# Expert rows by way of DRAM: a scattered input, stored outputs and an indirect fetch in a two-layer decoder trunk

## What was changed

The tokens' normalised rows are scattered to DRAM by indirect DMA, each to the places of its two items, after the places were zeroed early in the kernel. Each item from 1 on loads its 128 rows and TensorE transposes them (`turn_rows`); item 0 is gathered as before. Outputs of items 0 to 6 are copied to `y_row`, stored by GpSimd's queue, and in item 7 fetched back per token by four indirect DMAs, which VectorE weighs and adds to the stream. Item 7 (and any item of overflow) still goes back by matmuls, with a zero-one matrix as one part (`back`) and the weight put on the output; that is two matmuls in place of three.

```diff
+            def load_rows(i):
+                sp.wait_ge(s_sent, 16 * 2 * TB)
+                sp.wait_ge(s_ga, i * 2)
+                sp.dma_start(x_row, h_rows[bass.ds(i * P, P), :]).then_inc(s_xrow, 16)
...
+                if following is not None:
+                    load_rows(following)
+                for q in range(RAW):
+                    at = (turns - 1) * RAW + q
+                    fill(MOE_U0 + q, moe_unit(i, at - RAW + 1), w_moe[e, at])
...
+            pool.wait_ge(s_blank, 16 * (ITEMS * P // ZERO_ROWS))
+            pool.wait_ge(s_hnorm, 1)
+            for c in range(2):
+                for t in range(TB):
+                    pool.indirect_dma_start(out=h_rows, out_offset=bass.IndirectOffsetOnAxis(ap=row_to[:, c, t:t + 1], axis=0),
+                                            in_=h_tok[:, t, :], in_offset=None).then_inc(s_sent, 16)
+            for i in range(SENT):
+                pool.wait_ge(s_yrow, 2 * i + 2)
+                pool.dma_start(y_rows[i * P:(i + 1) * P, :], y_row).then_inc(s_kept, 16)
+                pool.wait_ge(s_kept, 16 * (i + 1))
+                pool.sem_inc(s_yfree, 1)
+            for c in range(2):
+                for t in range(TB):
+                    pool.indirect_dma_start(out=r_row[2 * c + t], out_offset=None, in_=y_rows,
+                                            in_offset=bass.IndirectOffsetOnAxis(ap=row_from[:, c, t:t + 1], axis=0)).then_inc(s_back, 16)
...
+            def turn_rows(i):
+                pe.wait_ge(s_xrow, i * 16)
+                for b in range(2):
+                    for j in range(4):
+                        d = 4 * b + j
+                        last = pe.transpose(bank[4 + b][:, j * P:(j + 1) * P], x_row[:, d * P:(d + 1) * P], ident[:])
+                    last.then_inc(s_ga, 1)
...
-                        product(bank[4 + 2 * ch + t][:], back_hi[:, t * P:(t + 1) * P], back_lo[:, t * P:(t + 1) * P],
-                                y_hi[:, ch * COL:(ch + 1) * COL], y_lo[:, ch * COL:(ch + 1) * COL],
-                                True, True).then_inc(s_cmb, 1)
-
-            head(0)
-            with pe.Fori(0, N_EXP - 1) as i:
-                middle(i)
-                pe.wait_ge(s_bkl, i + 1)
+                        to, rows = bank[4 + 2 * ch + t][:], back[:, t * P:(t + 1) * P]
+                        pe.matmul(to, rows, y_hi[:, ch * COL:(ch + 1) * COL], start=True, stop=False)
+                        pe.matmul(to, rows, y_lo[:, ch * COL:(ch + 1) * COL], start=False, stop=True).then_inc(s_cmb, 1)
+
+            gather(0)
+            first_group(0, 0)
+            with pe.Fori(0, SENT) as i:
+                middle(i, sent=True)
                 act_transpose(1, 1, ff0(i + 1))
-                gather(i + 1)
+                turn_rows(i + 1)
                 last_down(i)
                 first_group(i + 1, ITEM_UNITS)
-                combine(i)
+                pe.wait_ge(s_yrow, i * 2 + 2)
...
+            def keep_output(i):
+                act.wait_ge(s_used, moe_unit(i, ITEM_UNITS))
+                act.wait_ge(s_yfree, i + 1)
+                for ch in range(2):
+                    act.copy(y_row[:, ch * COL:(ch + 1) * COL], bank[2 + ch][:]).then_inc(s_yrow, 1)
...
-            with dve.Fori(0, N_EXP - 1) as i:
-                middle(i, has_next=True)
+            with dve.Fori(0, SENT) as i:
+                middle(i, sent=True)
                 split_at(i, ITEM_UNITS)
                 split_act(1, 1, ff0(i + 1))
                 split_at(i, ITEM_UNITS + 1)
                 split_gathered(i + 1)
-                split_output(i)
                 split_at(i, ITEM_UNITS + 2)
                 turn(lambda j: split_at(i, ITEM_UNITS + j), 0, 0, 1, ff0(i + 1))
-                add_output(i)
-            middle(N_EXP - 1)
+            dve.sem_inc(s_xs, 4 * SENT)
+            weigh_picked(SENT)
+            middle(SENT)
+            dve.wait_ge(s_back, 16 * 2 * TB)
+            for c in range(2):
+                for t in range(TB):
+                    last = dve.scalar_tensor_tensor(out=xs[:, t, :], in0=r_row[2 * c + t], scalar=r_back_w[:, c, t:t + 1],
+                                                    in1=xs[:, t, :], op0=ALU.mult, op1=ALU.add)
+                link(last)
             split_act(1, 1, ff0(N_EXP))
             split_output(N_EXP - 1)
             add_output(N_EXP - 1)
```

More of the change, by code:

```diff
@@ L54 @@
 TAIL = ITEM_UNITS - 4
+SENT = N_EXP - 1
+ZERO_ROWS = 64
 QKT_BLOCKS = QK_LEN // (2 * DH)
@@ L130, in sem @@
             return ctx.enter_context(nc.semaphore(name))
+        h_rows = nc.dram_tensor("h_rows", (ITEMS * P, D), F32, kind="Internal").ap()
+        y_rows = nc.dram_tensor("y_rows", (SENT * P, D), F32, kind="Internal").ap()
         bank = [ctx.enter_context(nc.psum_tensor(f"bank{i}", [P, COL], F32)) for i in range(8)]
@@ L169, in bass_trunk @@
         pick = aT_hi[:, 1, FG:2 * FG].rearrange("p (t c) -> p t c", t=TB)
-        back_hi = sb("back_hi", [P, T], F32R)
-        back_lo = sb("back_lo", [P, T], F32R)
+        back = sb("back", [P, T], F32R)
+        slot_w = sb("slot_w", [P, 1])
         y_hi = aT_hi[:, :, :].rearrange("p n c -> p (n c)")
@@ L189, in bass_trunk @@
         item_slot, item_w = table(TB, ITEMS), table(TB, ITEMS)
+        r_isover, r_dest, r_first_w, r_second_w = (table(TB, N_EXP) for _ in range(4))
+        r_shift = table(N_EXP)
+        r_to, r_back_w = table(2, TB), table(2, TB)
+        x_row, y_row = flat[:, 4 * D:5 * D], flat[:, 5 * D:6 * D]
+        kT_flat = kT[:, :, :].rearrange("p s t -> p (s t)")
+        r_row = [kT_flat[:, 0:D], kT_flat[:, D:2 * D], kT_flat[:, 2 * D:3 * D], flat[:, 3 * D:4 * D]]
+        zeros = kT[DH:P, :, :].rearrange("p (s two) t -> p s two t", two=2)[:, 0:4, 0, :]
         meta = sb("meta", [1, 4], I32)
+        row_to = sb("row_to", [P, 2, TB], I32)
+        row_from = sb("row_from", [P, 2, TB], I32)
         ident = sb("ident", [P, P])
@@ L276, in bass_trunk @@
         s_dh = sem("s_dh")
+        s_blank = sem("s_blank")
+        s_hnorm = sem("s_hnorm")
+        s_sent = sem("s_sent")
+        s_xrow = sem("s_xrow")
+        s_yrow = sem("s_yrow")
+        s_kept = sem("s_kept")
+        s_yfree = sem("s_yfree")
+        s_back = sem("s_back")
         s_dve = sem("s_dve")
@@ L343, in _, with item_stream @@
                 fill(u, u - RAW + 1 if u >= RAW else None, w_dense[u])
+                if u == RAW:
+                    sp.wait_ge(s_zero, 2)
+                if RAW <= u < RAW + ITEMS * P // ZERO_ROWS:
+                    r = (u - RAW) * ZERO_ROWS
+                    sp.dma_start(h_rows[r:r + ZERO_ROWS, :].rearrange("p (s t) -> p s t", s=4), zeros).then_inc(s_blank, 16)
                 if u == 0:
                     load_x(1)
-            def item_stream(i, e):
-                with sp.Fori(0, ITEM_UNITS // RAW) as turn:
+            def load_rows(i):
+                sp.wait_ge(s_sent, 16 * 2 * TB)
+                sp.wait_ge(s_ga, i * 2)
+                sp.dma_start(x_row, h_rows[bass.ds(i * P, P), :]).then_inc(s_xrow, 16)
+            def item_stream(i, e, following=None):
+                turns = ITEM_UNITS // RAW
+                with sp.Fori(0, turns - 1) as turn:
                     for q in range(RAW):
                         fill(MOE_U0 + q, turn * RAW + moe_unit(i, q - RAW + 1), w_moe[e, turn * RAW + q])
-            with sp.Fori(0, N_EXP) as e:
-                item_stream(e, e)
+                if following is not None:
[3 more added lines that the diff above has]
+                    fill(MOE_U0 + q, moe_unit(i, at - RAW + 1), w_moe[e, at])
+            item_stream(0, 0, 1)
+            with sp.Fori(1, SENT) as e:
+                item_stream(e, e, e + 1)
+            item_stream(SENT, SENT)
             sp.wait_ge(s_meta, 1)
@@ L359, in _ @@
                     e = sp.value_load(meta[0:1, bass.ds(i - (N_EXP - 1), 1)], min_val=0, max_val=N_EXP - 1)
+                    load_rows(i)
                     item_stream(i, e)
@@ L372, in row @@
                 return a.rearrange("(o c) -> o c", o=1).broadcast_to([P, n])
+            for done, n in ((s_yfree, 1), (s_pickw, SENT), (s_bk, SENT), (s_bkh, SENT), (s_bkl, SENT),
+                            (s_yh, 2 * SENT), (s_yl, 2 * SENT), (s_cmb, 4 * SENT)):
+                pool.sem_inc(done, n)
             pool.memset(kT[DH:P, :, :].rearrange("p (s two) t -> p s two t", two=2)[:, :, 0, :], 0.0).then_inc(s_zero, 1)
@@ L419, in _ @@
             pool.tensor_copy(meta[:], r_meta[0:1, :]).then_inc(s_meta, 1)
+            link(pool.tensor_tensor(r_shift, r_cum, c_expert, ALU.subtract))
+            link(pool.tensor_scalar(r_shift, r_shift, float(N_EXP - 2), float(P), ALU.add, ALU.mult))
+            link(pool.tensor_scalar(r_isover, r_rank, float(P), None, ALU.is_gt))
+            link(pool.tensor_tensor(r_isover, r_isover, over(r_shift, TB), ALU.mult))
+            link(pool.tensor_scalar(r_hot, c_expert, float(P), -1.0, ALU.mult, ALU.add))
```

(67 more changed lines are left out.)

## The program it belongs to

```python
# two layers: three token mixers, gates, then a channel mixer; T=256 tokens, D=1024, 8 experts, top 2, expert width 3584
for layer in range(DEPTH):
    ...
    h = rms_norm(x, norm_ffn[layer])
    idx = layer // 2
    if layer % 2 == 0:
        x = x + swiglu(h, w_ff_gate[idx], w_ff_up[idx], w_ff_down[idx])
    else:
        x = x + moe_swiglu(h, w_router[idx], w_moe_gate[idx], w_moe_up[idx], w_moe_down[idx])
return rms_norm(x, norm_final)

def moe_swiglu(h, w_router, w_gate, w_up, w_down):
    logits = jnp.einsum('btd,de->bte', h, w_router, preferred_element_type=jnp.float32)
    top_val, top_idx = lax.top_k(logits, TOP_K)
    top_w = jax.nn.softmax(top_val, axis=-1)
    combine = jnp.sum(jax.nn.one_hot(top_idx, N_EXPERTS, dtype=jnp.float32)
                      * top_w[..., None], axis=-2).astype(h.dtype)
    out = jnp.zeros_like(h)
    for e in range(N_EXPERTS):
        out = out + combine[..., e:e + 1] * swiglu(h, w_gate[e], w_up[e], w_down[e])
    return out
```

## Baseline

| what | before |
|---|---|
| median of three runs | 1632.66 us (1632.24 to 1636.29) |
| profiled execution, its span | 1635.88 us, 1633.9 us |
| PE busy | 1606.2 us (98%) |
| DVE, ACT, POOL busy | 1261.5 (77%), 1063.4 (65%), 35.1 us (2%) |
| chain that ended last | PE 95%, DVE 3%, ACT 1%, issue 1% |
| HBM read, written | 452.75 MB, 1.05 MB |

### Its profile

How to read it: one execution, slowest core, us unless ns; L and a number is a source line. 1 busy time by engine, 2 the same in 40 slices (tenths; PEclk the granted TensorE clock), 3 DMA queues, 4 the chain that set the end, 5 groups by cost and what they waited for, 6 DMA issues and landing times.

```text
span 1633.9 us, 21702 instructions
## 1 busy us (share of the span) xinstructions
PE 1606.2 (98%) x7565; PEld 1331.2 (81%) x7565; DVE 1261.5 (77%) x1240; ACT 1063.4 (65%) x1114; POOL 35.1 (2%) x56
## 2 busy tenths in 40 slices
PE   8999999999999999999999999999999999999997
PEld 6888788887888877888888888888888888888885
DVE  5664765545655587888888888988888888898986
ACT  5566554444666655776776776776776776776775
POOL 0000000000000006000000000000000000000000
PEclk9999999999999998999999999999999999999999
DMA  9542455454543444998998998998998998998993
GB/s 349 181 148 110 154 186 202 180 187 159 195 181 129 147 168 182 374 372 311 378 371 314 369 372 314 371 372 314 369 378 310 373 371 329 355 371 333 354 372 118
DMA packets 65049, 454.38 MB, mean 278 GB/s; under 512 B 8384, under 2 KB 8640, under 8 KB 10096
## 3 DMA queue, kind: packets, MB, share of 16 engines
q1 hardware_dynamic: 64656, 452.57, 73.0%
q0 software_dynamic: 352, 1.25, 0.2%
HBM read 452.75 MB, written 1.05 MB: 278 GB/s over the span
## 4 chain that ended last, share of the span: by engine, by line
PE 95%; DVE 3%; ACT 1%; issue 1%; DMA 0%; DVEq 0%; SPq 0%; ACTq 0%
PE bank L426 29%; PE bank L428 29%; PE bank L427 29%; PE bank L635 2%; PE bank L506 1%; PE bank L528 1%; PE bank L743 1%; PE bank L742 1%; PE bank L456 1%; PE bank L516 1%; DVE gates L1233 0%; ACT w_hi L814 0%; PE bank L476 0%; PE bank L490 0%; DVE w_lo L1128 0%
## 5 line engine op out<-in xcount | busy, mean ns | idle before, releaser
L1128 DVE TENSOR_TENSOR w_lo<-raw_ring,w_hi 128x2048 fp32r<-128x2048 f32 x429 | 982.4, 2292 | 214.0 <-ACT w_hi L814 203.6
L814 ACT CAST w_hi<-raw_ring 128x2048 fp32r<-128x2048 f32 x429 | 819.4, 1912 | 132.8 <-PE bank L428 129.9
L426 PE MATMUL bank<-w_hi,xg_hi 128*128 128x512 f32 x896 | 360.4, 402 | 0.0
L428 PE MATMUL bank<-w_hi,xg_lo 128*128 128x512 f32 x896 | 351.1, 392 | 0.0
L427 PE MATMUL bank<-w_lo,xg_hi 128*128 128x512 f32 x896 | 349.7, 390 | 0.0
L426 PE MATMUL bank<-w_hi,t_hi 128*128 128x512 f32 x656 | 263.4, 402 | 3.2 <-DVE t_lo L1156 1.8
L428 PE MATMUL bank<-w_hi,t_lo 128*128 128x512 f32 x656 | 255.9, 390 | 0.0
L427 PE MATMUL bank<-w_lo,t_hi 128*128 128x512 f32 x656 | 255.6, 390 | 0.0
L426 PE MATMUL bank<-w_hi,aT_hi 128*128 128x512 f32 x536 | 210.2, 392 | 0.9 <-DVE aT_lo L1314 0.9
L428 PE MATMUL bank<-w_hi,aT_lo 128*128 128x512 f32 x536 | 208.9, 390 | 0.0
L427 PE MATMUL bank<-w_lo,aT_hi 128*128 128x512 f32 x536 | 208.6, 389 | 0.0
(11 more groups left out here) (168 smaller groups left out, 1018.3 us busy)
## 6 DMA issues: line engine op xcount, KB each, us to landing
raw_ring<-in_w_moe SPq DMA_DIRECT2D x336, 1024.0 KB, 4.8
raw_ring<-in_w_dense SPq DMA_DIRECT2D x93, 1024.0 KB, 4.8
xs<-in_x SPq DMA_DIRECT2D x2, 512.0 KB, 6.0
out<-work SPq DMA_DIRECT2D x4, 256.0 KB, 2.4
qT<-in_gain_ffn POOLq DMA_DIRECT2D x1, 512.0 KB, 5.7
qT<-in_gain_final POOLq DMA_DIRECT2D x1, 512.0 KB, 4.3
mask<-in_c_masks SPq DMA_DIRECT2D x1, 384.0 KB, 12.2
val<-in_c_route POOLq DMA_DIRECT2D x1, 200.0 KB, 5.4
```

The source lines that it names most:

```text
L426: pe.matmul(to, l_hi, r_hi, start=first, stop=False)
L428: return pe.matmul(to, l_lo, r_hi, start=False, stop=last)
L814: act.copy(w_hi[:, u % SPLIT, :], raw_ring[:, u % RAW, :]).then_inc(s_hi, 1)
L1128: dve.tensor_tensor(w_lo[:, s, :], raw_ring[:, u % RAW, :], w_hi[:, s, :].bitcast(F32), ALU.subtract).then_inc(s_lo, 1)
```

## Timing with the edit

New time over old: 0.985, so faster.

The changed kernel takes 1610.7 us (median of four runs, 1608.08 to 1612.85) against 1632.61 us: 21.9 us less, a ratio of 0.985 with a 95% interval of 0.9835 to 0.9865.

The account below looks back on a forecast made before the run. The prediction took TensorE, never resting among the experts, as the bound until another engine ends later. From 1632.7 us it took 28 over seven borders and added 3.4 at the end: 1608 us, range 1599 to 1619.

Parts of the forecast that it names:

- the output route: At each border, the combine's twelve matmuls (2.7 us) and two transposes of the weights (0.2 us) leave TensorE's time.
- The shorter gather: At each border, eight transposes replace 32 matmuls; TensorE can start the next item only 1.1 us earlier, not 2.7.
- the prediction's strongest way to a slower kernel: At each border, added rows and writes empty the ring, TensorE waits 7 us at seven borders: 1657 us; slower 0.03.
- The step that failed: At the kernel's end, adds before the last split cost 3.8 us, fewer matmuls return about 0.4: 3.4 us added.
- the four adds: Before the last split of activations, about 5 us on VectorE, idle only 1.28 us there: end moves by 3.8 us.
- four fewer combining matmuls: At the end, the combine has four matmuls less, giving back about 0.4 us.
- Seven borders: Where one item meets the next: about 1.1 + 2.7 + 0.2 = 4.0 us saved each, 28 us over seven.

## Review

### Why the prediction was right, and where its end was wrong

An item is the work of one expert on up to 128 tokens; a border is where one item ends on TensorE and the next begins, and there are seven.

**The main cause of the gain is the output route.** TensorE had no idle time among the experts, so the twelve combining matmuls and the two transposes of weights that left it at each item left the time. With the outputs alone sent by DRAM, and the inputs gathered as before, a border came every 121.68 us in place of 124.80, with TensorE busy throughout: 3.12 us of the 4.06 that the whole change saves at a border. The prediction had 2.9 for these matmuls and transposes, counted at the pace of their neighbours.

**The shorter gather came out only in part, as forecast.** Removing 32 matmuls for eight transposes takes about 2.7 us of work off TensorE. The prediction let only 1.1 of it through, since VectorE, which splits in a fixed order, has the low part of the new input ready no sooner. With the inputs alone sent by DRAM a border came 0.95 us earlier. The rest is a wait: TensorE stands 1.2 us for the low part of the last activations, which the prediction did not name, and 0.2 us for that of the new input, which it did and which sets the start of the next item. It was shown by taking the cause away: with the same work, VectorE splitting the activations ahead of a weight unit, and ScalarE and VectorE taking the new input ahead of the following one, the waits went and a border came every 119.36 us in place of 120.74.

**DMA stayed off the path, as forecast.** Within an item DMA's share stood at 0.96 already, so the prediction's strongest way to a slower kernel was that the added rows empty the ring of weights and TensorE waits 7 us at each border. With the rows loaded and stored twice, DMA went from 373 to 384 GB/s and the border still came every 120.74 us. The page "HBM Reference" of the Trainium skill, section "Specifications (TRN2)", gives about 358 GB/s as a core's share of the HBM's rate and says that a core streaming alone measures well above it; this trace agrees, with 384 GB/s over 120.73 us.

**The step that failed is the end.** In the last item VectorE adds the fetched outputs to the stream ahead of its last split of activations, and the last down projection waits for that split. The prediction charged 3.4 us: 3.8 for the four adds, less 0.4 for four fewer combining matmuls. From the last transposes to the end it came to 5.0 us (17.88 to 22.87). The wait was sized well, by some luck: from transposes to last down projection it was 1.31 us and is 4.96, 3.65 more. (The prediction's "about 5 us" for the adds is what they took, 4.99, but eight halves at the 0.69 us that it started from make 5.5.) From the last start of that projection's matmuls to the end 13.91 us became 13.11, so 0.8 came back; no row gave the 0.4. Missed was what the wait does to the clock: from the first to the last start of the twelve matmuls of the last down projection it was 2.66 us and is 4.80, 2.14 more that no term of the sum held. The stretch of these matmuls shows the granted clock, 1.00 before and 0.52 after:

```profile
core 0: us, PE busy (x) PEld busy (x) DVE busy (x) ACT busy (x) POOL busy (x), PEclk, DMA share, GB/s
1617.30:1620.30 3.00, 2.97 (x12) 2.17 (x12) 0.00 (x0) 0.00 (x0) 0.00 (x0) 1.00 0.00 0
```

```profile
core 0: us, PE busy (x) PEld busy (x) DVE busy (x) ACT busy (x) POOL busy (x), PEclk, DMA share, GB/s
1589.00:1594.00 5.00, 4.91 (x12) 3.79 (x12) 0.04 (x1) 0.00 (x0) 0.00 (x0) 0.52 0.00 0
```

The level after is 1.2 GHz, behind 4.58 us without a matmul. With the adds spread over the middle of the last item TensorE waited 0.92 us, the same twelve ran at a granted clock of 1.00, and the end was 5.8 us shorter, of which the item itself took 2.6 back. The page "TensorE: Matmul & The Clock Gate" of the Trainium skill says in Part 1 that the half clock is the state of an idle engine and that activity releases it; the trace agrees: the twelve matmuls bring the clock back, and the last of them takes 0.39 us again.

**The sum.** Seven borders were forecast at 28 us and came to 27.9 (24.4 + 3.5). So close a figure is partly luck, as the outputs gave 0.2 us a border more than counted and the inputs 0.15 less. The end cost 1.6 us more than forecast. The median lies 2.7 us above the 1608 us predicted, inside the range of 1599 to 1619; the other 1.1 us are less than the spread of the four runs, 1608.08 to 1612.85.

### What to carry to other kernels

When one engine is busy without a break, work taken off it counts in full only as far as the next operand is ready; look in the timeline at what the work was covering, and reorder the engines that feed it in the same step (here 1.38 us a border were lying behind the order of two splits). Work moved to the end of a kernel should be charged twice: for the wait, and for TensorE's clock after it. Here a wait of 4.58 us was followed by half the clock, while behind the waits of 0.92 and 1.2 us it stayed at 1.00. An engine at 88% busy (VectorE in an item) is no free place for such work either: spread out, half of the adds' time came back as a longer item.

### What the runs showed of the hardware

Small GpSimd instructions grow tenfold when they start during VectorE's subtraction of two SBUF tensors (the low part of a weight unit). In the timeline after:

```profile
625.60 0.24 POOL L457 TENSOR_SCALAR gates<-gates 128x8 f32<-128x8 f32 x1
...
631.27 0.20 POOL L446 TENSOR_TENSOR gates<-gates 128x1 f32<-128x1 f32 x1
...
631.50 2.29 DVE L1220 TENSOR_TENSOR w_lo<-raw_ring,w_hi 128x2048 fp32r<-128x2048 f32 x1 [0.32 <-ACT w_hi L896]
...
631.55 2.33 POOL L457 TENSOR_SCALAR gates<-gates 128x8 f32<-128x8 f32 x1
```

An instruction on eight columns, which took 0.24 us with VectorE idle, starts behind VectorE's and ends 0.09 us after it. From 620 us on, the 20 small ones that start during such a subtraction, or within 3 ns of it, take 2.07 to 2.39 us, and the 47 others 0.18 to 0.28. The page "SBUF — State Buffer" of the Trainium skill, section "SBUF: two separate sides", says that VectorE with two SBUF inputs and a GpSimd instruction that reads SBUF share a port pair, which the one that starts first holds for its whole instruction while the other waits; the rows agree. It cost TensorE nothing here: it was busy for the whole of 640 to 738 us, and the first load of rows waited only 1.3 us for the scatter and was issued at 706.15 us, 32 us ahead of the transposes at 738.84. Of GpSimd's added 53 us of busy time about 27 are of this kind and 20 are the issue of eight indirect DMAs (2.1 to 3.2 us each).
